# Half of the convolution taps of the delta rule moved from DVE to GpSimd

### What is the reference?

```python
def causal_dwconv_2(x, w):
    k, s = w.shape[0], x.shape[1]
    xp = jnp.pad(x, ((0, 0), (k - 1, 0), (0, 0)))
    y = xp[:, 0:s] * w[0]
    for j in range(1, k):
        y = y + xp[:, j:j + s] * w[j]
    return y

def mixer_c(x, w_in, conv_w, a_log, dt_bias, norm_g, w_out):
    b, s = x.shape[:2]
    proj = x @ w_in
    qkv = jax.nn.silu(causal_dwconv_2(proj[..., :3 * C_WIDTH], conv_w))
    ...
    q = q * lax.rsqrt(jnp.sum(q * q, -1, keepdims=True) + NORM_EPS)
    k = k * lax.rsqrt(jnp.sum(k * k, -1, keepdims=True) + NORM_EPS)
    ...
```

### What does the change do?

For the second tile of each block the three taps go to GpSimd, each as a multiplication by the tap into a buffer of its own (`cc.tap`) and an addition. ScalarE's SiLU, one instruction for both tiles, waits for both engines. The loop on GpSimd stands behind the load of the stage's tables.

```diff
+        G = Signal(semaphore("gpsimd_results"))
...
+        cc.tap = spare[:, 2060 + T + P:2060 + 2 * T + P]
...
                 act.wait_ge(*V["c_conv", (sec, m)])
+                act.wait_ge(*G["c_conv", (sec, m)])
...
-                for j in range(2):
-                    for t in range(2, -1, -1):
-                        stt(cn[:, j, :], pd[:, j, t:t + T], vcol("c_conv_w", 24 * t + 8 * part_of + m + j),
-                            cn[:, j, :], ALU.mult, ALU.add, "c_conv", (sec, m))
+                for t in range(2, -1, -1):
+                    stt(cn[:, 0, :], pd[:, 0, t:t + T], vcol("c_conv_w", 24 * t + 8 * part_of + m), cn[:, 0, :],
+                        ALU.mult, ALU.add, "c_conv", (sec, m))
...
+            def taps():
+                pool.wait_ge(s_in, 32)
+                for i, (sec, m) in enumerate(BLOCKS_C):
+                    if sec == "cz":
+                        continue
+                    cn, pd = cc.con[i % 2], cc.pad[i % 2]
+                    pool.wait_ge(*S["c_con", sec, m])
+                    for t in range(2, -1, -1):
+                        at = 24 * t + 8 * ("cq", "ck", "cv").index(sec) + m + 1
+                        if G.value:
+                            pool.wait_ge(*G.newest())
+                        pool.tensor_scalar(cc.tap, pd[:, 1, t:t + T], vcol("c_conv_w", at), None,
+                                           ALU.mult).then_inc(*G("tap"))
+                        pool.wait_ge(*G.newest())
+                        pool.tensor_tensor(cn[:, 1, :], cn[:, 1, :], cc.tap, ALU.add).then_inc(*G("c_conv", (sec, m)))
...
                     pool.dma_start(cc.tab, ins["tabc"]).then_inc(s_tab, 16)
+                    taps()
```

More of the change, by code:

```diff
@@ L2416, in sync @@
             sp.wait_ge(s_out, 16)
-        for program in (tensor, scalar, vector):
+        for program in (tensor, scalar, vector, gpsimd):
             program(Counting())
-        for signal in (W, M, HI, LO, S, V, ADA_DONE):
+        for signal in (W, M, HI, LO, S, V, G, ADA_DONE):
             signal.again()
```

### What did one profiled run look like?

One profiled execution on the slowest core, in us unless ns is written; L12 is line 12 of the kernel. 1 busy time (PEld: TensorE's weight loads), 2 busy tenths in 40 slices (PEclk: granted clock), 3 DMA queues, 4 the chain that ended last, 5 costly groups with the idle time before them and its releaser, 6 DMA issues.

```text
span 2502.0 us, 36960 instructions
## 1 busy us (share of the span) xinstructions
PE 2246.1 (90%) x15006; PEld 2054.0 (82%) x15006; DVE 1544.4 (62%) x2002; ACT 1151.6 (46%) x1464; POOL 11.0 (0%) x24
## 2 busy tenths in 40 slices
PE   2988989998988989999999659998999799979997
PEld 2976988987976988998998549985997699869985
DVE  6664668775664568765555667545554676657545
ACT  2454435553454435654443435444543654435443
POOL 0000000000000000000000000000000000000000
PEclk9998989998998989999999879998999889989998
DMA  7753635764753535655553225551655221125550
GB/s 286 248 185 137 209 118 203 228 228 148 250 187 139 205 101 187 195 188 197 181 191 138 83 101 205 184 188 66 238 187 167 97 90 61 49 87 193 188 188 26
DMA packets 109912, 409.28 MB, mean 164 GB/s; under 512 B 12304, under 2 KB 12304, under 8 KB 108208
## 3 DMA queue, kind: packets, MB, share of 16 engines
q1 hardware_dynamic: 107568, 392.22, 46.2%
q0 software_dynamic: 2176, 14.71, 1.6%
HBM read 405.83 MB, written 1.05 MB: 163 GB/s over the span
## 4 chain that ended last, share of the span: by engine, by line
PE 74%; DVE 15%; ACT 5%; issue 4%; DMA 1%; DVEq 0%; ACTq 0%; SPq 0%
PE psum L604 15%; PE psum L605 15%; PE psum L606 15%; PE psum L677 5%; PE psum L679 5%; PE psum L678 5%; DVE work L1730 3%; DVE cut_lo L1773 3%; PE psum L1015 3%; ACT work L1209 2%; DVE work L1741 2%; ACT cut_hi L1218 1%; DMA raw<-in_stream 1%; DVE work L1737 1%; DVE x_tok L1730 1%
## 5 line engine op out<-in xcount | busy, mean ns | idle before, releaser
L1773 DVE TENSOR_TENSOR cut_lo<-raw,cut_hi 128x1024 fp32r<-128x1024 f32 x649 | 780.3, 1221 | 477.5 <-ACT cut_hi L1218 476.1
L604 PE MATMUL psum<-h_hi,cut_hi 128*128 128x256 f32 x3328 | 971.7, 292 | 62.4 <-DVE cut_lo L1773 41.0
L605 PE MATMUL psum<-h_lo,cut_hi 128*128 128x256 f32 x3328 | 961.5, 289 | 0.0
L606 PE MATMUL psum<-h_hi,cut_lo 128*128 128x256 f32 x3328 | 959.6, 288 | 0.0
L1218 ACT ACTIVATE cut_hi<-raw 128x1024 fp32r<-128x1024 f32 x649 | 665.3, 1053 | 468.5 <-PE psum L606 247.8
L604 PEld LDWEIGHTS psum<-h_hi,cut_hi 128*128 128x128 f32 x3328 | 658.3, 198 | 77.5 <-issue 50.9
L605 PEld LDWEIGHTS psum<-h_lo,cut_hi 128*128 128x128 f32 x3328 | 658.4, 198 | 1.4 <-issue 1.4
L606 PEld LDWEIGHTS psum<-h_hi,cut_lo 128*128 128x128 f32 x3328 | 657.5, 198 | 0.0
L677 PE MATMUL psum<-cut_hi,g_hi 128*128 128x512 f32 x656 | 259.7, 396 | 5.4 <-DVE cut_lo L1773 3.2
L678 PE MATMUL psum<-cut_lo,g_hi 128*128 128x512 f32 x656 | 258.3, 394 | 0.0
L679 PE MATMUL psum<-cut_hi,g_lo 128*128 128x512 f32 x656 | 258.1, 394 | 0.0
(11 more groups left out here) (159 smaller groups left out, 1874.2 us busy)
## 6 DMA issues: line engine op xcount, KB each, us to landing
raw<-in_stream SPq DMA_DIRECT2D x745, 512.0 KB, 4.3
work<-in_ln_rows POOLq DMA_DIRECT2D x6, 1024.0 KB, 5.1
work<-in_tab POOLq DMA_DIRECT2D x2, 1664.0 KB, 7.2
work<-in_tabc POOLq DMA_DIRECT2D x1, 1088.0 KB, 5.3
x_tok<-in_x POOLq DMA_DIRECT2D x1, 1024.0 KB, 10.0
work<-in_taba POOLq DMA_DIRECT2D x1, 1024.0 KB, 5.0
out<-x_tok SPq DMA_DIRECT2D x1, 1024.0 KB, 3.9
work<-in_c_row SPq DMA_DIRECT2D x1, 512.0 KB, 3.6
```

The source lines that it names most:

```text
L604: pe.matmul(out, hi, pair[0][:, k, :], start=first, stop=False)
L605: pe.matmul(out, hi, pair[1][:, k, :], start=False, stop=False)
L606: third = pe.matmul(out, lo, pair[0][:, k, :], start=False, stop=last)
L1773: dve.tensor_tensor(cut_lo[slot_of[n]], raw[s % RAW_SLOTS][:, :, :], cut_hi[slot_of[n]].bitcast(F32), ALU.subtract).then_inc(*LO(n))
```

### How fast was the old version?

| | |
|---|---|
| median of three runs | 2504.68 us |
| profiled execution | 2503.8 us, span 2502.0 us |
| TensorE matmul busy | 2246.1 us (90%) |
| DVE busy | 1544.4 us (62%) |
| ScalarE busy | 1151.6 us (46%) |
| GpSimd busy | 11.0 us |
| 1984 to 2008 us of the span: TensorE, DVE, ScalarE | 24.00, 17.20, 20.15 us busy of 24.00 |

### Faster or slower?

The kernel now needs 0.54% more time.

The changed kernel took 2517.84 us (median of four runs, 2517.14 to 2520.43) beside 2504.47 us of the kernel before (four runs): a ratio of 1.0054 (95% interval 1.0037 to 1.0071), 13.4 us slower. Its profiled span is 2516.2 us.

The account below looks back on a forecast made before the run. The prediction took the chain through ScalarE and DVE's taps in the stage's first blocks as the bound, TensorE having almost no slack. Three exposed blocks, +4.7 us, less 1.6 us credit, net +3 us: 2508 us, range 2502 to 2516.

Parts of the forecast that it names:

- Where it is lost: First blocks of the delta rule's stage: almost no slack, TensorE waits only 0.4 us; later blocks have several steps of it.
- What an exposed block costs: First blocks of the stage: GpSimd's six instructions last 4.7 us against 3.1 us on DVE, 1.6 us more each.
- the upper bound: GpSimd's chain of a block: six instructions at twice a DVE tap's time, 6.2 us.
- The sum: Start of the delta rule's stage: +4.7 us for exposed blocks, less 1.6 us credited to DVE, net +3 us.
- How many blocks: Start of the delta rule's stage: three exposed blocks before DVE's reciprocal releases the normalisation products, +4.7 us together.
- The credit for DVE: Later taps that delay DVE's own work: one halved block credited, 1.6 us.
- The other side that was named: First blocks: GpSimd's chain over 6.2 us, sharing memory access with DVE's subtractions, four or five exposed, 2515 us; slower: 0.40.
- the +8 that it states: First blocks: the sum in us if all six GpSimd instructions took 1.96 times DVE's time.

### Why was the prediction wrong: GpSimd's chain was stopped by the engine it relieved?

The forecast was 2508 us, no change that counts. The change made the kernel 13.4 us slower (2517.84 us, ratio 1.0054).

**The main cause.** ScalarE's SiLU of a block waits for GpSimd's six dependent instructions. In the first blocks of the stage they last 7.8 us where DVE's six taps lasted 3.1, and nothing there has slack. Of the 7.8 us, 5.9 are GpSimd's own speed and 1.9 are time in which DVE's weight subtractions hold GpSimd up. When DVE did those subtractions only after GpSimd's block, the block took 5.9 us and the kernel's ratio fell from 1.0054 to 1.0014, that is from 13.4 to about 3.5 us. TensorE, which waits for the end of two such blocks, stood idle 8.5 us at once; its granted clock fell to 0.50 meanwhile, and the products that followed ran more slowly (2.8 us up to the levels).

**Where it is lost: right.** The forecast held that the first blocks have no slack, since TensorE waited only 0.4 us for the first normalisation, and that later blocks have several steps of it. With GpSimd in the last six blocks alone the ratio was 1.0000; in the first six alone 1.0046. By the trace the very last block costs another 0.8 us.

**What an exposed block costs: the step that failed.** The forecast put GpSimd's chain at 4.7 us, the middle between six instructions at a DVE tap's price and at twice that (6.2 us), so 1.6 us more for each exposed block. It lasted 7.8 us, 4.7 us more than DVE's taps. Without the subtractions beside it the chain is 5.9 us: a multiplication of 0.92 us and an addition of 0.73, with about 0.09 us between any two and a slower first pair (1.22 and 0.86 us) beside DVE's taps. So the upper bound was nearly the plain price. The sum had no term at all for the time that DVE's subtractions hold GpSimd up, 1.9 us a block, nor for TensorE's clock. Beside DVE it is 7.8, 7.8, 8.4 and 7.1 us in blocks three to six. Up to the first reciprocal two such blocks stand in the chain: 2 x (7.8 - 3.1) = 9.4 us of the 10.2 us that the trace shows (from the stage's table load, 20.3 us before and 30.5 after). With the subtractions moved behind, 2 x (5.9 - 3.1) = 5.6 us, and the trace shows 5.6 (25.9 us).

**How many blocks: three forecast, two found, and TensorE's clock.** The forecast counted three blocks in the chain. Three blocks' taps stand before the first reciprocal, but only the third and fourth block of the stage lengthen the way to it: in DVE's program the reciprocal follows DVE's own taps of the fifth block, and GpSimd's end 4.5 us after it starts (2022.1 against 2017.6 us). The sixth block's SiLU made TensorE wait 1.1 us more. From the table load to the levels the loss is 11.7 us: 9.0 us more idle time of TensorE, and 2.8 us in which it ran the same products more slowly (67.8 us busy instead of 65.0, at a mean granted clock of 0.83 instead of 0.87). With the subtractions behind GpSimd's block the loss there is only 3.3 us: 4.4 us more idle time, and about 1 us less busy time at a clock of 0.90. So the 1.9 us that the subtractions add to a block cost more than twice their length: of the 8.4 us between the two kernels about 4.6 are idle time and 3.8 are busy time. That the clock fell because of the long wait is read from the traces (the kernel with GpSimd in the first six blocks alone shows the same); no run changed the clock alone.

**The credit for DVE: not seen.** The forecast gave 1.6 us back for a halved block on DVE. DVE's busy time fell by 10.8 us, not by the 17.5 us that 36 taps had taken, since GpSimd holds up DVE as well (a pair of subtractions 2.90 us instead of 2.36). With GpSimd in the last six blocks alone, where that relief should show, the time to the second reciprocal was 0.8 us longer, not shorter.

**The other side that was named.** The forecast's one sentence for "slower" had a chain of over 6.2 us, shared access to memory with DVE's two-operand subtractions, and four or five exposed blocks, at 2515 us. Its chain and its shared access were found; they stood as the exception and had to be the sum. Its number of blocks was not: two carried most of the loss, at 4.7 us each, and TensorE's slower clock added to them, so that 2515 us came near the measured time is in part luck. The subtractions are the largest group of DVE's work (780.3 of 1544.4 us busy before), and they come right behind the taps in its program: that the two would overlap could be read from the order of the instructions.

**The hold-up and the ratio.** The Trainium skill (SBUF — State Buffer, "Who interferes with whom") says that a DVE instruction with two SBUF inputs contends with a GpSimd instruction that reads SBUF. The trace agrees: a GpSimd multiplication of 0.92 us became 2.83 us beside a pair of such subtractions. The ratio of 1.96 that the Trainium skill (GPSIMD Engine Reference, 3.1) gives for an addition would, as an estimate (6 x 0.52 x 1.96), have made six instructions 6.1 us; the trace has 5.9 us without the subtractions. By the forecast's own terms this gives +7.4 us, not the +8 that it states. The agreement is one of the sum: for 128x256 the trace has an addition at 0.73 us on GpSimd and an instruction of two tensors (L1730) at 0.42 us on DVE, a ratio of 1.7, and GpSimd's multiplication takes 0.92 us.

What stays open is how much of the loss is DVE's own. With all taps on DVE and GpSimd working beside it the time was unchanged (1.0002, 0.999 to 1.0015), but the trace of that run has 3.4 us more up to the levels, part of it a wait for a buffer, and six taps at 3.64 instead of 3.09 us. And of the 13.4 us the marks place 12.4 (up to the second reciprocal); the rest is within what the runs of one kernel differ by.

### What carries over to other kernels?

Work moved to an idle engine must be priced by its chain up to the instruction that waits for it, not by the busy time it takes off the other engine: here 17.5 us were taken off an engine that wasn't the limit, and 4.7 us were added to each step of a chain without slack. A wait that long can cost more than itself: here TensorE's clock was at half speed after it. Before moving elementwise work from DVE to GpSimd, see what DVE will do at that very time: here its subtractions of 128x1024, with both inputs in SBUF, held GpSimd up until they ended. If it is moved all the same, take blocks with slack (the last six cost nothing) or order DVE's two-input work behind GpSimd's.

### What did the runs show of the hardware?

- Two subtractions back to back on DVE (1.77 and 1.21 us) held a GpSimd instruction up to the end of the second; it did not get in between. It ended 0.7 us after them, though it needs 0.92 us undisturbed.
- DVE's taps of 128x256 have two inputs in SBUF too, but beside three of them back to back (1.63 us) GpSimd's multiplication and addition took 1.22 and 0.86 us instead of 0.92 and 0.73, and the multiplication was over before the taps were.
- On GpSimd the multiplication by a column (one tensor input) took longer than the addition of two tensors, 0.92 against 0.73 us for 128x256, with DVE silent. On DVE both together are one instruction of 0.49 us.
- GpSimd's first multiplication of the kernel took 2.17 us.
- TensorE's granted clock went to 0.50 (1.2 GHz) in a wait of 8.5 us and was 0.50 from 2008 to 2016 us; a product of the sum of squares then took 0.63 us, where it took 0.38 us at 1.00 (2.4 GHz).
